# The gates of a recurrence at other places between the down projections of an MLP

### Which function is being tuned?

```python
def sq_relu_mlp(h, w_up, w_down):
    return jnp.square(jax.nn.relu(h @ w_up)) @ w_down

def rglru_mixer(gate_in, x_in, conv_w, conv_b, w_a, b_a, w_x, b_x, lam):
    xc = causal_conv(x_in, conv_w) + conv_b          # width 4
    r = sigmoid(blockdiag(xc, w_a) + b_a)
    i = sigmoid(blockdiag(xc, w_x) + b_x)
    log_a = LRU_C * r * log_sigmoid(lam)
    a = exp(log_a)
    b = sqrt(-expm1(2.0 * log_a)) * (i * xc)
    h = scan(h_t = a_t * h_{t-1} + b_t)
    return h * gelu(gate_in)

x = x + rmsnorm(mix, norm_w[layer, 1])
h = rmsnorm(x, norm_w[layer, 2])
x = x + rmsnorm(sq_relu_mlp(h, w_mlp_up[layer], w_mlp_down[layer]), norm_w[layer, 3])
```

### What does the change do?

The gates of steps 1 to 3 and gate 1 of step 0 stand behind other groups, with two groups instead of one between the two gates of a step. In ScalarE's queue step 1's logarithm and root move behind the first square, and step 2's tanhs and step 3's copy behind the fourth; in VectorE's, the first weighing precedes step 2's convolution, and the other three precede step 1's scan.

```diff
--- before.py
+++ after.py
@@ -978,7 +978,7 @@
                     pe.wait_ge(S["ii"], tt // 4 * 4)
                 transposes(1, 0, tt, 3)
 
-            GATE_AT = {0: (0, 0), 1: (0, 1), 4: (1, 0), 5: (1, 1), 8: (2, 0), 9: (2, 1), 16: (3, 0), 17: (3, 1)}
+            GATE_AT = {2: (0, 1), 6: (1, 0), 8: (1, 1), 12: (2, 0), 14: (2, 1), 19: (3, 0), 21: (3, 1)}
 
             def mlp_down(l, n):
                 lru = l == 0 and n >= 1
@@ -1447,11 +1447,6 @@
                         lru_r(i0 + 1)
                         lru_i(i0 + 1)
                         lru_xh(i0 + 2)
-                        lru_ln(i0 + 1)
-                        lru_root(i0 + 1)
-                        lru_r(i0 + 2)
-                        lru_i(i0 + 2)
-                        lru_xh(i0 + 3)
                     for t4 in range(4):
                         k = 16 * l + 4 * n + t4
                         act.wait_ge(S["dn"], l * 128 + n * 32 + 12 + t4 + 1)
@@ -1459,10 +1454,16 @@
                             act.wait_ge(S["os0"], k)
                         act.wait_ge(S["os"], POST[l, 3] + 4 * n)
                         e.activation(out=junk[1][:, 0:512], in_=banks[4 + t4][:, :], func=AF.Square, scale=1.0 / 32, accum_out=ys0[:, t4:t4 + 1]).then_inc(S["os0"], 1)
+                        if lru and t4 == 0:
+                            lru_ln(i0 + 1)
+                            lru_root(i0 + 1)
                     act.wait_ge(S["os0"], 16 * l + 4 * n + 4)
                     e.activation(out=ys0[:, :], in_=ys0[:, :], func=AF.Identity, bias=EPS).then_inc(S["ob"], 1)
                     act.wait_ge(S["ob"], 4 * l + n + 1)
                     if lru:
+                        lru_r(i0 + 2)
+                        lru_i(i0 + 2)
+                        lru_xh(i0 + 3)
                         lru_ln(i0 + 2)
                         lru_root(i0 + 2)
                         lru_r(i0 + 3)
@@ -1899,12 +1900,14 @@
                         lru_conv(i0 + 1)
                         lru_scan(i0)
                         lru_in(i0 + 1)
+                    weigh0(l, n, 0)
+                    if lru:
                         lru_conv(i0 + 2)
+                    for t4 in range(1, 4):
+                        weigh0(l, n, t4)
+                    if lru:
                         lru_scan(i0 + 1)
                         lru_in(i0 + 2)
-                    for t4 in range(4):
-                        weigh0(l, n, t4)
-                    if lru:
                         lru_conv(i0 + 3)
                         lru_scan(i0 + 2)
                         lru_in(i0 + 3)
```

### What does the profiler show before the change?

One profiled execution on the slowest core, in us unless ns is written; L12 is line 12 of the kernel. 1 busy time (PEld: TensorE's weight loads), 2 busy tenths in 40 slices (PEclk: granted clock), 3 DMA queues, 4 the chain that ended last, 5 costly groups with the idle time before them and its releaser, 6 DMA issues.

```text
span 1763.6 us, 25898 instructions; the slowest of 8 cores (1757.4 to 1763.6 us)
## 1 busy us (share of the span) xinstructions
PE 1624.7 (92%) x8408; PEld 763.5 (43%) x8408; DVE 814.8 (46%) x1167; ACT 904.0 (51%) x1694; POOL 96.2 (5%) x116
## 2 busy tenths in 40 slices
PE   4899799998999998998999997887999999999998
PEld 2444344443444443443444443444444444444443
DVE  5568745554941334543543536543683142241422
ACT  5546689997941344444443556557783032231321
POOL 0100000000002001000000111000000000000000
PEclk9899999999999999999999998999999999999999
DMA  9999999999999753454453440001514354454542
GB/s 280 115 118 108 155 110 108 108 160 173 126 221 206 203 191 120 147 212 143 144 176 135 151 148 24 13 1 48 179 53 174 144 198 160 167 185 150 194 164 96
DMA packets 84067, 251.66 MB, mean 143 GB/s; under 512 B 7889, under 2 KB 53730, under 8 KB 64610
## 3 DMA queue, kind: packets, MB, share of 16 engines
q1 hardware_dynamic: 35296, 195.63, 33.5%
q0 software_dynamic: 48448, 54.37, 26.3%
q10 hardware_dynamic: 194, 0.02, 0.0%
HBM read 279.69 MB, written 61.87 MB: 194 GB/s over the span
## 4 chain that ended last, share of the span: by engine, by line
PE 75%; ACT 10%; issue 6%; DVE 5%; DMA 2%; ACTq 0%; DVEq 0%; SPq 0%
PE psum L1005 23%; PE psum L965 22%; PE psum L867 3%; PE psum L850 3%; PE psum L905 3%; PE psum L739 3%; PE psum L1050 2%; ACT arena L1159 2%; PE psum L757 2%; PE psum L1097 2%; PE psum L929 2%; ACT arena L1500 1%; PE psum L726 1%; PE psum L667 1%; PE psum L1073 1%
## 5 line engine op out<-in xcount | busy, mean ns | idle before, releaser
L965 PE MATMUL psum<-hT,wbuf 128*128 128x512 bf16 x2048 | 449.0, 381 | 1.7 <-DVE arena L1847 1.7
L1005 PE MATMUL psum<-wbuf,mixT 128*128 128x512 bf16 x2048 | 448.7, 380 | 0.0
L1005 PEld LDWEIGHTS psum<-wbuf,mixT 128*128 128x128 bf16 x2048 | 200.6, 98 | 240.6 <-issue 2.0
L965 PEld LDWEIGHTS psum<-hT,wbuf 128*128 128x128 bf16 x2048 | 200.2, 98 | 240.4 <-issue 4.7
L1870 DVE TENSOR_TENSOR mixT<-ftmp 128x512 bf16<-128x512 f32 x256 | 176.2, 691 | 245.9 <-ACT ftmp L1427 245.9
L1427 ACT ACTIVATE ftmp<-psum 128x512 f32<-128x512 f32 x256 | 151.9, 597 | 260.4 <-PE psum L965 258.8
L1324 ACT ACTIVATE arena<-psum,ncum_p 128x512 bf16<-128x512 f32 (+1 forms) x320 | 171.8, 660 | 12.4 <-PE psum L852 7.2
L867 PE MATMUL psum<-arena,x_tm 128*128 128x512 bf16 (+1 forms) x320 | 111.7, 350 | 12.4 <-DVE arena L1740 5.7
L905 PE MATMUL psum<-wbuf,mixT 128*128 128x512 bf16 x512 | 118.1, 387 | 1.4 <-issue 1.3
L1500 ACT ACTIVATE arena<-psum 128x1024 bf16<-128x1024 f32 (+2 forms) x88 | 72.0, 844 | 56.1 <-PE psum L1076 38.1
L1607 DVE SCALAR_TENSOR_TENSOR arena<-x_tm,sr,arena 128x1024 bf16<-128x1024 f32 x64 | 81.7, 1279 | 40.6 <-ACT sr L1166 21.0
(11 more groups left out here) (185 smaller groups left out, 1888.1 us busy)
## 6 DMA issues: line engine op xcount, KB each, us to landing
wbuf<-wsb SPq DMA_DIRECT2D x145, 1024.0 KB, 4.9
wsb<-w_up POOLq DMA_DIRECT2D x16, 1024.0 KB, 49.1
wsb<-w_dn POOLq DMA_DIRECT2D x16, 1024.0 KB, 56.5
x_tm<-x SPq DMA_DIRECT2D x28, 512.0 KB, 16.4
xsp<-x_tm SPq DMA_DIRECT2D x16, 512.0 KB, 8.3
x_tm<-xsp SPq DMA_DIRECT2D x16, 512.0 KB, 13.1
wsb<-w_in POOLq DMA_DIRECT2D x7, 1024.0 KB, 39.4
out<-x_tm POOLq DMA_DIRECT2D x12, 512.0 KB, 5.7
```

The lines of the kernel that those rows point to most:

```text
L965: ins = e.matmul(banks[(2, 0, 1)[f % 3]][:, :], lhsT=wb(i)[:, c, tok(f % 4)], rhs=hT[:, c, blk(n)], start=(c == 0), stop=(c == 7))
L1005: ins = e.matmul(banks[4 + t4][:, :], lhsT=uT[:, f, tok(t4)], rhs=wb(i)[:, f8, :], start=(fg == 0 and f8 == 0), stop=(fg == 3 and f8 == 7))
```

### How fast was the old version?

| | |
|---|---|
| time, median of 3 runs | 1769.82 us (1767.68 to 1770.35) |
| profiled execution | 1765.18 us, span 1763.6 us |
| TensorE busy | 1624.7 us, 92% |
| ScalarE busy | 904.0 us, 51% |
| VectorE busy | 814.8 us, 46% |
| down projections (L1005) | 2048 matmuls, 448.7 us |
| TensorE waits at gates (L950), pass 1 | 3.7 us on VectorE (L1807), 1.5 us on ScalarE (L1390) |
| the same, pass 2 | 3.8 us and 1.6 us |
| the same, pass 3 | 3.4 us and 1.1 us |

### Faster or slower?

The edit saved 0.98% of the run time.

The changed kernel took 1751.57 us (median of four runs, 1750.21 to 1754.28) against 1769.82 us before (median of three); the ratio is 0.9902, 95% interval 0.9882 to 0.9921, which is 14.0 to 20.9 us. Many executions on the two chips of the experiments had a pair of cores at a granted clock near 0.97, so times from there are of executions in which every core was granted 0.975 or more; with most of the others counted, the ratio of the change run again is 0.9941 (0.9881 to 1.0002). On the chip that ran both kernels again, before took 1767.65 us (median of 11) and the changed kernel 1751.2 us (median of four), 16.4 us less. Pooled over chips it is 1767.16 us (median of 17 later runs of before, 1761.5 to 1771.9) and 1751.57 us (median of eight), 15.6 us less.

A forecast was written before the change was run, and what follows sets the result against it. The prediction took TensorE in layer 0's down projections to bound the kernel, stopped only at the recurrence's gates. Stops of 15.1 us less 4.6 us remaining save 10.5 us, giving 1759.5 us, range 1756 to 1765.

The forecast's parts named there:

- the short stop at each second gate: Between a step's two gates: two groups give 3.8 us where 2.58 us is needed, so three stops of about 0.5 us go.
- step 1's first gate keeps about 0.75 us of its 2.5: Step 0's second gate to step 1's first: chain of 7.85 us against four groups of 7.1 us; 2.5 us shrinks to about 0.75.
- step 2's about 0.8 of 1.2: Step 2's first gate: estimated chain of 8.1 us against 7.3 us of groups, so a stop of 0.8 us instead of 1.2.
- step 3 does not wait: Step 3's gates: with five groups ahead, TensorE should not wait there.
- Step 2's weighing: A square and a weighing now ahead of step 2's convolution lengthen the chain to an estimated 8.1 us, keeping a 0.8 us stop.
- the saving of 10.5 us: Layer 0's down projections, three passes: 15.1 us of stops before, 4.6 us left, so 10.5 us saved.
- The way to slower: Step 3's later roots delay the second half's squares: each pass loses 5 us against 3.5 saved, about 1774 us; slower chance 0.04.

### Why the gain was larger than forecast

**The main cause.** The kernel got faster because TensorE's matmul stream in layer 0's down projections is no longer stopped at the recurrence's gates. Listed idle at the gates fell from 15.1 to 4.7 us in three passes, and the stretch of these passes from 352.2 us (mean of eight cores) to 338.1 us. Putting back one stop alone, with step 1's first gate one group earlier in the changed kernel, made the stretch 8.5 to 10 us longer and the kernel 1759.4 us instead of 1751.6.

**Which stops go: right.** The forecast was that the short stop at each second gate goes with two groups between the gates of a step, that step 1's first gate keeps about 0.75 us of its 2.5, step 2's about 0.8 of 1.2, and that step 3 does not wait. Measured in the first pass of core 6 (the slowest core before): none at the second gates, 0.78, 0.60 and none; in the third pass step 1's first gate kept 1.18. Listed idle fell by 10.4 us for a forecast saving of 10.5. The time forecast from it was 1759.5 us (1769.82 - 10.5 is 1759.3), the measured one 1751.57.

A second gate needs so much distance because, in the kernel before, step 1's first tanh (for r) takes a table load of 1.28 us and a tanh of 0.69 us between the gates. The Trainium skill, "ScalarE: Activation LUTs", section "What ACT_TABLE_LOAD costs", has about 1283 ns for the load, and the trace agrees with that. The page adds a drain of about 1380 ns for every switch. In this trace the tanh begins 0.02 us after the load ends (load 687.40 to 688.68, tanh at 688.70), and the load ahead of step 0's exponential begins 0.01 us after the tanh before it ends (680.11 and 680.12), so no such drain is seen.

**Step 2's weighing: right in kind, a little large.** That the weighing ahead of step 2's convolution would keep a stop there was right: with the weighing moved behind the convolution the three passes took 336.2 instead of 338.1 us. It was forecast at 0.8 us and was 0.60.

**The step that failed: the saving of 10.5 us.** The forecast took the 15.1 us of listed idle in the three passes, less the 4.6 us that it left there, as all that would be saved. So it priced a stop at its listed idle alone, and the passes gave 14.1 us on average over the cores. Two costs were missing.

- Refill. By the profile's modelled ends, a group's last matmul ends 0.16 us after the next group could start (1.89 us long, 1.73 from start to start), so a stop costs 0.16 us more than its idle. Core 6 lost eight stops (14 to 6): 1.3 us. With the short stops taken out of the kernel before, one listed at 0.52 us gave back 0.69 us.
- The clock. Behind the long stop at step 1's first gate, 2.5 to 2.9 us, the granted clock fell in 14 of 24 passes of the kernel before (eight cores, three passes), and matmuls then took up to 0.43 us from start to start instead of 0.22, which is 1.2 instead of 2.4 GHz. On core 6 this was one fall, in pass 3, of about 1.7 us. The Trainium skill, "TensorE: Matmul & The Clock Gate", section "Wait — 56ns, not 53.3ns?", gives 426.7 and 215.7 ns for 512 columns at the two levels, and the trace agrees (0.427 us, and 1.728 us for eight at the higher level).

On core 6 the sum is 10.4 + 1.3 + 1.7 = 13.4 us, and its stretch of passes fell by 13.4 us. But most of the fall's 1.7 us was hidden there, as the stops behind it shrank: that third pass has 4.5 us of listed idle, and one without a fall on another core has 5.7. So the close match of 10.4 with the forecast's 10.5 us owes something to luck. A plainer sum leaves the falls out first. The passes of before that had none take 136.87, 137.03 and 77.30 us, 351.2 in all, 13.1 us over the changed kernel. That is 16.3 - 4.65 = 11.6 us of listed idle and 1.4 us of refill for nine stops. The falls add 1.0 us net on average (352.2 against 351.2). Most of the gain is therefore idle time and refill; the clock's net part was small before, because short stops behind it hid most of its cost.

That the clock belongs to the long stop was shown from both sides: with that stop alone shortened to 0.8 us in the kernel before, no core's clock fell in any of 24 passes; with it alone put back into the changed kernel, it fell in 17 of 24, and each such pass took 1.4 to 1.8 us more than its neighbours at 134.3.

**The base, and what stays open.** The measured time lies 7.9 us under the forecast. The passes explain 3.6 us of that (14.1 against 10.5). The forecast started at 1769.82 us, the median of three runs, and 17 later executions of the same kernel on other chips had a median of 1767.16 us, so part of the first difference of 18 us may be the base and not the change. Against that base the gain is 15.6 us, while the mean core gained 13.3; why the slowest core gained more than the mean one stays open. Falls of the clock in these passes are not likely the reason: with the long stop alone shortened in the kernel before, none was left in its profile, and the time still stood 8.0 us above the mean core (7.5 before, 5.3 in the changed kernel).

**The way to slower that did not come.** Step 3's roots, four groups later, were feared to hold up the second half's squares. In the changed kernel's first pass step 3's root ended at 723.64 us (722.92 + 0.72) and the square began at 724.98, as its group ended; 1.3 us were left. No new stop appeared in the next up projection.

**What could not be separated.** The changed order of squares and weighings was not run for step 2 without the new places of step 2's gates, nor the reverse. This is by reading the queues: gates behind the twelfth counted group need the banks freed by a weighing that the old order puts behind them, and the new order needs the first half ended before step 2's tanh. Each half by itself would wait for itself.

### What carries over to other kernels?

Where a serial chain of small steps hangs in a matmul stream, count the distance of each step in matmul groups and put the dependent matmul at least as far behind as the chain takes: one more group at each second gate took away its stop of about 0.5 us. Price a stop of TensorE by the length of the stage with and without it and not by the idle time in the profile: here a stop of 2.5 us cost up to 1.7 us more in slower matmuls behind it. And look at what a removed stop was hiding. Taking only the short ones out gave 1.4 us of the 3 us of idle that they listed, because the falls of the clock ahead of them then showed in full and the second half's first group waited 0.24 us in each pass for a weighing.

### What did the runs show that was not expected?

- A stop of TensorE of 2.5 to 2.9 us in a stream that was otherwise dense was followed by a fall of the granted clock in 46 of 72 passes (14, 15 and 17 of 24 in three kernels); where the longest stop was 1.2 us, in none of 96 passes (four profiles). A fall cost about 1.7 us of matmul time; net of the stops that it hid, a pass took 0.2 to 1.0 us longer in the kernel before and 1.3 to 1.8 us longer in the two kernels where no short stop stood right behind it.
- The same stop in the same kernel is followed by a fall on one core or pass and not on another (134.3 against 136.1 us in neighbouring passes of one core). What decides between them was not found. Without the long stop all cores' stretches agreed within 0.1 us, with it they differed by 1.2 to 2.0 us.
